# Array parts for small matmuls, half-matrix weight buffers and a reordered routing and last stage in a one-core decoder block with a routed FFN

## The edit

Small matmuls use parts of the PE array: products over 64 rows are made on rows 0 to 63 and 64 to 127 without zero padding, and matmuls for different column groups follow each other alternately. The modulation takes its four column groups in turn for each k. Each slot of the expert ring is two halves, each with its own semaphore and its own release. The reading of ring data goes through `piece` and `chunk`. In the stage between the output projection and the first gate, the multiplication by scale2 is done by halves, shift2 is put in order earlier, the remainder of the bias is subtracted by VectorE and not by GpSimd, the gathering of the first pair is built before the combination weights, and the first combination and the transposition of the weights come after the first gate. In the last stage, ScalarE squares out of PSUM, VectorE multiplies by normf out of PSUM, and both scale the result in half rows.

```diff
...
+        HOME = [[U_WB, U_WA], [U_OUT, U_OUT + 1], None, None]
+
+        def piece(slot, j):
+
+            half = ring[:, slot, 4096 * j:4096 * j + 4096] if HOME[slot] is None else unit(HOME[slot][j])
+            return half.rearrange("p (k n) -> p k n", k=4)
+
+        def chunk(slot, k):
+            return piece(slot, k // 4)[:, k % 4, :]
...
+            def load_half(e, kind, slot, j):
                 src = WEIGHTS[kind][bass.ds(e, 1), :, :]
                 if kind == 2:
-                    rows = src.rearrange("a (f p r) n -> p (a f) r n", p=P, r=2)
-                    dst = dst.rearrange("p (f r) n -> p f r n", r=2)
-                    sp.dma_start(dst[:, 0:2], rows[:, 0:2]).then_inc(down_half[odd], 16)
-                    sp.dma_start(dst[:, 2:4], rows[:, 2:4]).then_inc(w_full[slot], 16)
+                    dst = piece(slot, j).rearrange("p (f r) n -> p f r n", r=2)
+                    src = src.rearrange("a (f p r) n -> p (a f) r n", p=P, r=2)[:, 2 * j:2 * j + 2]
                 else:
-                    sp.dma_start(dst, src.rearrange("a (p k) n -> p (a k) n", p=P)).then_inc(w_full[slot], 16)
-
-
+                    dst, src = piece(slot, j), src.rearrange("a (p k) n -> p (a k) n", p=P)[:, 4 * j:4 * j + 4, :]
+                sp.dma_start(dst, src).then_inc(w_full[slot][j], 16)
+
+            def load_matrix(e, kind, slot):
+                for j in range(2):
+                    load_half(e, kind, slot, j)
+
+            wait_multiplied(U_WB)
+            load_half(0, 0, 0, 0)
             sp.wait_ge(sem["yf_ready"], 1)
-            load_matrix(0, 2, 2, 0)
-            load_matrix(1, 0, 3, 1)
-            for u in (U_WB, U_WA, U_OUT + 1):
-                wait_multiplied(u)
-            load_matrix(0, 0, 0, 0)
-            load_matrix(0, 1, 1, 0)
+            load_matrix(0, 2, 2)
+            load_matrix(1, 0, 3)
+            wait_multiplied(U_WA)
+            load_half(0, 0, 0, 1)
+            wait_multiplied(U_OUT + 1)
+            load_matrix(0, 1, 1)
+            FIRST_HALF = [sem["gate_first"], sem["up_first"], sem["down_first"]]
...
+            def reload(m):
+
+                e, kind = (m - 4) // 3, (m - 4) % 3
                 if kind == 0:
                     turns[0] = sp.value_load(TURNS[0:1, bass.ds(e + 1, 1)], min_val=1, max_val=MAX_TURNS)
+                sp.wait_ge(FIRST_HALF[kind], e + 1)
+                sp.wait_ge(FURTHER[kind], turns[0])
+                load_half(m // 3, m % 3, m % 4, 0)
                 sp.wait_ge(DONE[kind], e + 1)
-                sp.wait_ge(FURTHER[kind], turns[0])
+                load_half(m // 3, m % 3, m % 4, 1)
...
+            for h in range(2):
+                for a, done in ((0, "act_result"), (1, "dve_result")):
+                    sp.wait_ge(sem[done], h + 1)
+                    sp.dma_start(out[0, P * a:P * a + P, 512 * h:512 * h + 512], x3[:, a, 512 * h:512 * h + 512]).then_inc(sem["result_stored"], 16)
+            sp.wait_ge(sem["result_stored"], 64)
...
-            for n, rows in enumerate((slice(0, 96), slice(64, 96))):
-                pool.wait_ge(sem["bias_part"], (1, 3)[n])
-                nc.gpsimd.tensor_tensor(biasraw[rows], biasraw[rows], bias3[rows], ALU.subtract).then_inc(sem["bias_rest"], 1)
-                pool.wait_ge(sem["bias_rest"], n + 1)
...
+                    for b in range(2):
+                        act.wait_ge(sem["gather_full"], 2 * p + b + 1)
+                        nc.scalar.activation(xe[:, pp, 4 * b:4 * b + 4].rearrange("p k s -> p (k s)"), PS[:, 1 + b, :], ACT.Copy).then_inc(sem["gather_read"], 1)
+                    if p == 0:
+                        act.wait_ge(sem["combT_full"], 1)
+                        nc.scalar.activation(PWT[0:NE, 1, :], PS[0:NE, 3, 0:T], ACT.Copy).then_inc(sem["combT_ready"], 1)
...
+            junk = GAB_t[:, 2048:4096].rearrange("p (n d) -> p n d", n=4)
+            for i, (a, h) in enumerate(QUARTERS):
+                act.wait_ge(sem["y_ready"], i + 1)
+                nc.scalar.activation(junk[:, i, :], PS[:, 4 + 2 * a + h, :], ACT.Square, accum_out=ss3half[:, a, h:h + 1]).then_inc(sem["y_squared"], 1)
+            act.wait_ge(sem["ss3_ready"], 2)
+            nc.scalar.activation(rstd3, ss3, ACT.Sqrt).then_inc(sem["rms3_ready"], 1)
+            act.wait_ge(sem["rstd3_ready"], 1)
+            act.wait_ge(sem["y_normed"], 3)
+            for h in range(2):
+                s = slice(512 * h, 512 * h + 512)
+                nc.scalar.activation(x3[:, 0, s], x3[:, 0, s], ACT.Identity, scale=rstd3[:, 0:1]).then_inc(sem["act_result"], 1)
...
+            in_rows = lambda v: v.rearrange("p (q k) -> p q k", k=KC)
+            by_k = lambda v: v.rearrange("p (k q) -> p q k", k=KC)
+            shift2k = QK_t[:, 0:1024]
+            link(V.tensor_copy(by_k(shift2k), in_rows(shift2b)))
+            link(V.memset(OUTe, 0.0))
+            mixed = PR_t[:, 1024:2048]
+            def take_rest(n, rows):
+                dve.wait_ge(sem["bias_part"], (1, 3)[n])
+                V.tensor_tensor(biasraw[rows], biasraw[rows], bias3[rows], ALU.subtract).then_inc(sem["bias_rest"], 1)
...
+                    if h == 1:
+                        V.tensor_tensor(ss2[:, a:a + 1], ss2half[:, a, 0:1], ss2half[:, a, 1:2], ALU.add).then_inc(sem["ss2_ready"], 1)
+                    V.tensor_tensor(by_k(h2[:, a, :])[:, q, :], in_rows(x3[:, a, :])[:, q, :], in_rows(scale2b)[:, q, :], ALU.mult)
+                    if a == 1 and h == 0:
+                        take_rest(1, slice(64, 96))
...
+                if a == 0:
+                    dve.wait_ge(sem["bias_loaded"], 16 * 8)
+                    V.tensor_tensor(OUTe[0:NE, :], bdown, gate2r, ALU.mult).then_inc(sem["prologue"], 1)
+                    take_rest(0, slice(0, 96))
...
+            gathering_of(0, 0)
             link(V.tensor_tensor(EX, EX, over(SM, TOPK), ALU.mult))
             for a in range(TT):
                 last = V.tensor_tensor(OH[:, a], OH[:, a], over(EX[:, a, :], NE), ALU.mult)
             link(last)
             V.tensor_reduce(COMB[:, :, 0:NE], OH.rearrange("p a k e -> p a e k"), AX_X, ALU.add).then_inc(sem["comb_ready"], 1)
...
+            for i, (a, h) in enumerate(QUARTERS):
+                s = slice(512 * h, 512 * h + 512)
+                dve.wait_ge(sem["y_squared"], i + 1)
+                if h == 1:
+                    link(V.tensor_tensor(ss3[:, a:a + 1], ss3half[:, a, 0:1], ss3half[:, a, 1:2], ALU.add))
+                    V.tensor_scalar(ss3[:, a:a + 1], ss3[:, a:a + 1], 1.0 / D, RMS_EPS, ALU.mult, ALU.add).then_inc(sem["ss3_ready"], 1)
+                V.tensor_tensor(x3[:, a, s], PS[:, 4 + 2 * a + h, :], normfb[:, s], ALU.mult).then_inc(sem["y_normed"], 1)
+            dve.wait_ge(sem["rms3_ready"], 1)
+            V.reciprocal(rstd3, rstd3).then_inc(sem["rstd3_ready"], 1)
+            dve.wait_ge(sem["rstd3_ready"], 1)
+            dve.wait_ge(sem["y_normed"], 4)
+            for h in range(2):
+                s = slice(512 * h, 512 * h + 512)
+                V.tensor_scalar(x3[:, 1, s], x3[:, 1, s], rstd3[:, 1:2], None, ALU.mult).then_inc(sem["dve_result"], 1)
...
-                for step in range(2 * part[0], 2 * part[1]):
-                    i, k = step // KC, step % KC
-                    if k == 0:
-                        full(n + i)
-                    w = unit(n + i).rearrange("p (k n) -> p k n", k=KC)
-                    for g in (2 * i, 2 * i + 1):
+                if part[0] == 0:
+                    full(n)
+                    full(n + 1)
+                for k in range(*part):
+                    for g in range(4):
+                        w = unit(n + g // 2).rearrange("p (k n) -> p k n", k=KC)
...
+            def head_sums(banks, x):
+
+                for step in range(2):
+                    for r in range(2):
+                        rows, b = slice(64 * r, 64 * r + 64), (step + r) % 2
+                        last = M.matmul(banks[rows, 512 * b:512 * b + 512], blk[rows, rows], x(rows, b), start=True, stop=True)
+                return last
...
-            for name, w in (("zw", w2), ("za", a2)):
-                ps, done = begin(name)
-                for q in range(HP):
-                    last = M.matmul(ps[:, T * q:T * q + T], w[:, P * q:P * q + P], PR[:, 12, 1:257], start=True, stop=True)
-                last.then_inc(done, 1)
+            zw, zw_done = begin("zw")
+            za, za_done = begin("za")
+            for q in range(HP):
+                at = slice(T * q, T * q + T)
+                last_w = M.matmul(zw[:, at], w2[0:64, P * q:P * q + P], PR[0:64, 12, 1:257], start=True, stop=True)
+                last_a = M.matmul(za[:, at], a2[64:128, P * q:P * q + P], PR[64:128, 12, 1:257], start=True, stop=True)
...
-                last = M.matmul(ps[:, P * place(h):P * place(h) + P], Qz[h % 2][:, h // 2, 0:P], QK[:, 4 + h // 2, 0:P], start=True, stop=True)
+                r = slice(64 * (h % 2), 64 * (h % 2) + 64)
```

(146 more changed lines are left out.)

174 lines of the change are left out of this document (57 added, 117 removed).

## The computation

```python
mod = silu(c) @ w_ada + b_ada            # shift1, scale1, gate1, shift2, scale2, gate2
h   = rms_norm(x, norm1_g) * (1 + scale1) + shift1
proj = h @ w_in                          # rwkv r,k,v,lora | q,k,v | two branch gates
y_a = rwkv7_mixer(proj[...]) @ w_branch_a   # delta-rule recurrence, 8 heads of 64
y_b = moba_attention(q, k, v) @ w_branch_b  # 8 heads of 64, causal here
x   = x + gate1 * ((sigmoid(g_a) * y_a + sigmoid(g_b) * y_b) @ w_out)
h2  = rms_norm(x, norm2_g) * (1 + scale2) + shift2
comb = softmax over the top 4 of (h2 @ router_w + router_b), spread to 32 columns
for e in range(32):
    gt  = minimum(h2 @ w_gate[e] + b_gate[e], 7.0)
    up  = clip(h2 @ w_up[e] + b_up[e], -7.0, 7.0)
    hid = (up + 1) * gt * sigmoid(1.702 * gt)
    y   = y + comb[:, e] * (hid @ w_down[e] + b_down[e])
out = rms_norm(x + gate2 * y, normf_g)
```

## The kernel as it stood

| | before |
|---|---|
| median of 3 runs | 1382.95 us (1382.19 to 1383.82) |
| profiled execution: its time, its span | 1384.67 us, 1382.8 us |
| mean granted TensorE clock | 0.984 |
| PE, PEld, DVE busy | 92%, 52%, 27% |
| ACT, POOL busy | 10%, 5% |
| HBM read, rate over the span | 464.96 MB, 337 GB/s |
| chain that ended last | PE 72%, DMA 21%, DVE 4%, ACT 2% |

### One profiled run, no edit

The page is one execution under the profiler, slowest core; times in us unless marked ns, Lnnn a source line. Parts: engine busy times, 40 slices in busy tenths (PEclk is TensorE's granted clock), DMA queues, the critical chain, the costliest instruction groups (busy, mean ns, idle before and its releaser), DMA issues.

```text
span 1382.8 us, 17707 instructions
## 1 busy us (share of the span) xinstructions
PE 1267.5 (92%) x7687; PEld 724.4 (52%) x7687; DVE 371.2 (27%) x617; ACT 141.3 (10%) x241; POOL 70.4 (5%) x113
## 2 busy tenths in 40 slices
PE   5999999999989999999898898987899999989895
PEld 3887779797654444444334343444344444534432
DVE  2273345354571121221211111111112121121213
ACT  0241300001030000000000000000000000000001
POOL 6000120101210000000000000000000000000000
PEclk9999999999989999999999999999999999999998
DMA  9933533406767999999999999996699999999993
GB/s 341 310 123 122 195 110 122 164 21 246 272 273 318 426 429 421 426 433 427 427 428 422 427 431 429 427 426 271 280 399 409 429 426 423 427 432 428 430 424 145
DMA packets 56188, 467.30 MB, mean 338 GB/s; under 512 B 3174, under 2 KB 5152, under 8 KB 31524
## 3 DMA queue, kind: packets, MB, share of 16 engines
q1 hardware_dynamic: 54820, 461.82, 81.1%
q0 software_dynamic: 1280, 4.21, 0.9%
HBM read 464.96 MB, written 1.06 MB: 337 GB/s over the span
## 4 chain that ended last, share of the span: by engine, by line
PE 72%; DMA 21%; DVE 4%; ACT 2%; issue 1%; SPq 0%; DVEq 0%; POOL 0%
PE PS L1425 25%; DMA ring<-in_exp_w_up 20%; PE PS L1441 12%; PE PS L1143 10%; PE PS L1401 5%; PE PS L1279 3%; PE PS L1088 2%; PE PS L1408 2%; PE PS L1269 2%; PE PS L1433 1%; ACT GAB_t L650 1%; PE PS L1250 1%; PE PS L1335 1%; PE PS L1348 1%; PE PS L1140 1%
## 5 line engine op out<-in xcount | busy, mean ns | idle before, releaser
L1425 PE MATMUL PS<-ring,GAB_t 128*64 128x256 f32 (+1 forms) x3072 | 470.2, 457 | 49.7 <-DMA ring<-in_exp_w_up 21.4
L1425 PEld LDWEIGHTS PS<-ring,GAB_t 128*64 128x64 f32 x3072 | 222.2, 138 | 277.2 <-issue 153.3
L1441 PE MATMUL PS<-ring,PR_t 128*64 128x512 f32 x1056 | 241.0, 598 | 18.8 <-ACT PR_t L657 18.1
L1441 PEld LDWEIGHTS PS<-ring,PR_t 128*64 128x64 f32 x1056 | 78.5, 137 | 138.6 <-issue 134.5
L1143 PE MATMUL PS<-hT_t,ring 128*128 128x256 f32 x608 | 136.1, 380 | 0.6 <-DVE hT_t L738 0.6
L1143 PEld LDWEIGHTS PS<-hT_t,ring 128*128 128x128 f32 x608 | 113.7, 190 | 16.4 <-issue 1.1
L1006 DVE TENSOR_SCALAR PR_t<-PS 128x512 f32<-128x512 f32 x32 | 22.1, 692 | 284.4 <-PE PS L1427 284.4
L1012 DVE TENSOR_SCALAR PR_t<-PS 128x256 f32<-128x256 f32 x64 | 27.2, 425 | 232.6 <-PE PS L1427 232.6
L984 DVE TENSOR_TENSOR PR_t<-PS,GAB_t 64x512 f32<-64x512 f32 x32 | 21.9, 684 | 208.7 <-PE PS L1441 208.7
L657 ACT ACTIVATE PR_t<-PS 128x256 f32<-128x256 f32 x64 | 24.5, 383 | 399.7 <-PE PS L1433 399.7
L1408 PE MATMUL PS<-PR_t,VM_t 128*128 128x512 f32 x136 | 62.9, 605 | 1.5 <-DVE PR_t L985 1.5
(11 more groups left out here) (312 smaller groups left out, 869.9 us busy)
## 6 DMA issues: line engine op xcount, KB each, us to landing
ring<-in_exp_w_down SPq DMA_DIRECT2D x64, 2048.0 KB, 24.3
ring<-in_exp_w_gate SPq DMA_DIRECT2D x32, 4096.0 KB, 30.3
ring<-in_exp_w_up SPq DMA_DIRECT2D x32, 4096.0 KB, 28.8
ring<-in_w_ada SPq DMA_DIRECT2D x12, 2048.0 KB, 8.2
ring<-in_w_in SPq DMA_DIRECT2D x10, 2048.0 KB, 13.0
ring<-in_w_out SPq DMA_DIRECT2D x2, 2048.0 KB, 11.3
ring<-in_w_branch_b SPq DMA_DIRECT2D x1, 2048.0 KB, 13.6
ring<-in_w_branch_a SPq DMA_DIRECT2D x1, 2048.0 KB, 7.8
```

The lines of the kernel that those rows point to most:

```text
L1425: last = M.matmul(o, x[:, s, :], quarters(w[:, s, :])[:, js, h, :], start=(s == 0), stop=False, tile_position=(0, 64 * h))
L1441: last = M.matmul(PS[64 * h:64 * h + 64, 3, :], hidT[:, q, 64 * f:64 * f + 64], w[:, 4 * (q // 2) + 2 * f + q % 2, 512 * h:512 * h + 512], ...
```

## On the chip

Run time went down by 1.4%.

The changed kernel takes 1363.08 us (median of 4 runs, 1361.88 to 1365.19) against 1382.9 us (4 runs); the ratio is 0.9856 with a 95% interval of 0.984 to 0.9873. That is 19.8 us faster, where 48.5 us were forecast, and outside the range of 1316 to 1354. The profiled execution took 1362.25 us, its span is 1360.5 us, so 22.3 us less than the span before. The profiled execution before took 1.8 us more than the median before, and the one after 0.8 us less than its median; that is the 2.5 us between 22.3 and 19.8.

The account below looks back on a forecast made before the run. The prediction took TensorE, then a VectorE chain to the first gate at 413.55 us, then expert-weight DMA as the limits. Its terms, 27 + 13 + 3.5 + 5 = 48.5 us, gave 1334 us, between 1316 and 1354.

Parts of the forecast that it names:

- the chain ahead of the gate gives 13 us: Ahead of the first gate: bias subtraction moved into VectorE's order, multiplication by halves, routing weights left for later; about 13 us.
- The part ahead of the gate gives 38 us gross and 27 net.: TensorE savings ahead of the first gate: 38 us, less a quarter to a third where VectorE is waited for: 27.
- The modulation with four column groups at once: Modulation matmuls: four column groups instead of two halve about 28 of 42.3 us behind the DMA-bound start; 14 us.
- The sums with alternating column parts: The recurrence's y sums alternate column parts, saving 2.2 of 4.4 us in the row shown.
- The row parts: Products of K=64 run as two row parts on TensorE, saving 7.8 of 15.5 us.
- the other smaller groups: Scores, attention output, gates of the LoRA and state: the same halving gives some 14 us more.
- The early restart of the stream gives 3.5 us.: Expert weight stream resumes when half of the first gate is multiplied, not all of its 7.09 us; 3.5 us.
- The end gives 5 us.: End of kernel: later-landing second half lets TensorE start early (2 us); the pipelined last stage gives 3 us.
- The strongest way to a slower kernel: Expert stream: 2 MB halves below 428 GB/s; five per cent of 902 us is 45 us; slower kernel 0.03.

## Review

### Why the prediction had the direction right and the size wrong

**The main cause of the outcome.** The kernel became 19.8 us faster because the stream of expert weights, which sets the end, begins earlier: the first gate, behind which the stream resumes, starts 15.1 us earlier. The stage up to the z products (the branch product from which the output projection's input is made) became 18.6 us shorter by TensorE work saved; with the modulation put back to two column groups at a time, 6.6 of these 18.6 us were lost again, and the rest is read from the trace. The part behind the last weights became 6.0 us shorter. Of the 26 us of expected gain that the profiled executions do not show, 16.5 were lost between the z products and the first gate. There 13 us were to be gained and 3.5 were lost, because the expert biases landed late. They come in eight small transfers (seven of biases and one of gate2), the last of which took 20.5 us to land, beside 12 MB of expert weights issued from 326.8 to 341.0 us. The change had also put VectorE's work on the biases ahead of the last h2. Holding back the second expert's gate matrix, and with it one half of the first, until the eight had landed brought the landing from 366.8 to 350.4 us, the first gate from 398.5 to 385.0 us and the kernel to 1350.3 us, 12.7 us faster than the changed kernel.

**The step that failed: "the chain ahead of the gate gives 13 us".** It cost 3.5 us (68.2 us from z to gate became 71.7). The forecast took two VectorE operations of 4.10 and 3.91 us, stretched while GpSimd was subtracting, and counted their excess as gained. They are gone, as forecast: the same operations now take 0.69 and 0.16 us. In the trace before, the long addition starts at 384.10 us inside a GpSimd operation of 4.07 us that starts at 383.57. The Trainium skill says in "SBUF — State Buffer", section "SBUF: two separate sides", that a VectorE operation with two inputs in SBUF and a GpSimd operation that reads SBUF take their shared port pair as an exclusive lock, and whoever comes second blocks. The trace agrees: with its two inputs the addition took 4.09 us, against 0.69 without GpSimd at work.

What the forecast left out is that the same order ties h2 to a transfer. ScalarE splits the biases before it takes the square root for the first 128 tokens, as it did before the change, and VectorE now subtracts them between the quarters of h2 (128 tokens by 512 columns each). Before the change the last of the eight transfers took 9.2 us and landed at 373.0 us, just as TensorE finished the output projection of the first 128 tokens (372.96 us), so the chain did not wait for it and only met GpSimd's subtraction behind it. A stage ahead of it that is 18.6 us shorter brought it only 6.2 us forward. The change itself has a part in this: it loads the halves of the first gate matrix as soon as their units come free, where the old kernel issued that matrix only at 386.8 us. When the first of the eight was issued, 2.1 of 8.4 MB of weights were still to move before, and 6.9 of 12.6 MB in the changed kernel. The price was 11.24 us of idle VectorE (4.4 of them waiting only for the two of the eight transfers that the split does not read), and then 4.6 us of subtraction in VectorE's order between the last quarters, the second of them behind 3.8 us of ScalarE's splitting. With the bias work moved off the normalization but the late landing kept, the gain was only 4.6 us (1358.5 us), as the work went on to hold up the routing. With the landing early and the order of the change kept, z to gate took 58.5 us instead of 68.2: 9.7 us of the 13 were there to be had. Part of that is the clock: from 380 to 393.5 us, behind this wait, the granted clock was 0.50 in the changed kernel, and with the early landing it was 0.81 from 374 to 380 us and 1.00 from there. The two remedies together, and a semaphore of its own for the six transfers that the split reads, were not tried.

The Trainium skill says in "DMA: Bandwidth & Descriptors", section "Queues, rings and completion order", that each DMA engine takes turns between the queues that have work, packet by packet. By that rule small transfers share the engines with a deep queue of large ones and do not stand wholly behind it. The trace agrees: from 347 to 357 us the queue of the small transfers moved 0.48 MB beside 2.69 MB of weights, and from 357 to 367 us again 0.48 MB beside 2.15. They moved steadily but slowly, while the half of the gate matrix that was issued ahead of them, at 340.7 us, landed only at 369.0.

**"The part ahead of the gate gives 38 us gross and 27 net."** It gave 18.6 us at the z stage. Two terms were clearly mis-sized.

- The modulation with four column groups at once does run at nearly twice the rate (6.20 us before and 3.43 to 3.59 us after for the same 32 products), but only 11.2 of the 15.9 us saved lie behind the start of the kernel. At the start the engine waits 9.7 us for w_ada instead, as all four groups need both of its units: there the modulation ends at 36.1 us, and with two groups at a time in the changed kernel at 33.0. So four groups lost 3.1 us at the start and gained 9.8 us behind it. With two groups at a time again, the z stage came 6.6 us later and the kernel took 1370.8 us, 7.8 more. The term was 14 us and measured 6.6 at the z stage.
- The sums with alternating column parts gained almost nothing. In the chain before, the attention output took 3.0 us and the y sums of the two chunks 1.95 and 3.04; after, 2.8, 1.90 and 2.77. Two or three matmuls on one half of the columns, followed by as many on the other half, had already overlapped. The forecast took half of the 4.4 us of one source line; the three lines of the y sums (4.4, 4.3 and 2.6 us busy) overlap each other in time and took 5.0 us together.

The row parts held their promise more or less: four products of 64 x 256 took 1.06 us where two padded ones of 128 x 512 took 1.72. Over the kernel that group of products fell from 15.5 to 9.1 us of busy time, where 7.8 us were to be saved. There are four such groups in each of the two chunks of the recurrence. In the changed kernel VectorE's masking of 1.24 us stands in the chain ahead of the last of the four and again behind it, where it stood only behind it before, so this wait ate a part of the gain. The whole preparation of the first chunk got 2.8 us shorter (15.7 to 12.9 us). What the other smaller groups gave one by one was not measured.

**"The early restart of the stream gives 3.5 us."** This is the second step that failed. The loads did restart 3.5 us before the first gate matmuls were over, and then stood from 415 to 420 us at 46 GB/s, as the next matrix was not yet half multiplied. In the 75 us from the start of the first gate the DMA engines moved 362 GB/s, and 369 GB/s before the change, so the early restart brought nothing over the old order. From the gate to the last up matrix only 1.2 us were gained. With the release by halves taken back but the halves still loaded one by one, the kernel took 1367.2 us, 4.1 us more; in the profiled executions 3.4 us of that lie in the stream. Part of it is at the start (350 GB/s in the same 75 us) and part around the expert with a further turn. There the changed kernel lost 21 us of DMA time (168 GB/s from 935 to 970 us) and the old one 29 (245 GB/s, then 283 from 970 to 1000 and 412 from 1000 to 1100). Against that the stream runs at 425 GB/s instead of 428; over some 930 us that is an estimate of 6.5 us. The rate did not come back when the release was whole again, so it is not the order of release. The size of the transfers, 2 MB instead of 4 for gate and up, is the candidate that remains; that was not tried.

**"The end gives 5 us."** It gave 6.0: 3.4 between the landing of the last up matrix and the last down matmul, and 2.6 in the last stage, for forecasts of 2 and 3. In the first of these some luck helped. After the landing 16 instructions fewer were left of one column pass, worth about 1.8 us (32 of them took 3.60 us at a granted clock of 1.00). The rest is the granted clock: in the old kernel the pass took 5.36 us at 0.68, and in the changed one the clock was 1.00 there.

The strongest way to a slower kernel, halves that run five per cent below the rate, did not come true: the loss was 0.7%.

### What to carry to other kernels

When a stage ahead of a transfer is made shorter, look up what else is in flight at the new time: bulk prefetches that start as soon as they can will meet the small transfer that the critical path needs, and one wait that puts the small one first can be worth more than the work saved. Before an engine's instructions are reordered to save its time, list which of them wait for a transfer, as everything behind them in program order inherits that wait. Busy times of single lines may overlap on TensorE: to size a group, take its first start and last end from the chain.

### What the runs showed of the hardware that was not expected

- Transfers of 128 KB issued beside megabytes of weights took 19.4 and 20.5 us to land; with the weights held back the same ones took 3.5 and 4.4 us.
- Four column groups of 32 with different moving data overlap fully: 32 products of 256 columns took 3.43 to 3.59 us with four at a time and 6.20 with two, and the z stage's 32 products of 256 columns on the whole array 13.84.
- Matmuls on different column halves overlapped also when they came in threes on one half and then threes on the other (24 products in 3.0 us, 2.8 when strictly alternating).
- The granted clock fell to 0.50 behind 6 us in which TensorE was busy for 1.4, and the gather of 32 instructions then took 5.75 us instead of 3.84.
